# Part of the S5 output tables computed beside the projection that uses the input tables

### What is the reference?

```python
def s5_direction(u, lam_re, lam_im, log_dt, b_c, h0):
    lam = lax.complex(lam_re, lam_im)
    dt = jnp.exp(log_dt)[:, None]
    a_bar = jnp.exp(lam * dt)
    b_bar = ((a_bar - 1.0) / lam)[..., None] * b_c
    bu = jnp.einsum('gpc,blgc->blgp', b_bar, u.astype(jnp.complex64))
    bu = bu.at[:, 0].add(a_bar[None] * h0)
    _, h = lax.associative_scan(_lin_combine, (a, bu), axis=1)
    return h

def trunk_layer(x, cond, p, s5_re0, s5_im0, gla0):
    mod = jax.nn.silu(cond) @ p['w_mod'] + p['b_mod']
    shift, scale, gate = jnp.split(mod[:, None, :], 3, axis=-1)
    h = rmsnorm(x, p['norm_g']) * (1.0 + scale) + shift
    proj = h @ p['w_in']
    u_a, gate_a, q, k, v, gate_b, g_low, m_a, m_b = jnp.split(proj, _split_points(), axis=-1)
    y_a, s5_re, s5_im = s5_branch(u_a, p, s5_re0, s5_im0)   # y = Re(C (h_f + h_b)) + D u, GELU, GLU
    y_a = y_a * jax.nn.silu(gate_a)
    y_b, gla_s = gla_branch(q, k, v, g_low, p, gla0)
    y_b = y_b * jax.nn.silu(gate_b)
    merged = jax.nn.sigmoid(m_a) * (y_a @ p['w_pa']) + jax.nn.sigmoid(m_b) * (y_b @ p['w_pb'])
    x = x + gate * (merged @ p['w_o'])
    return x, s5_re, s5_im, gla_s
# two layers, D_MODEL 1024, 32 S5 groups of 16 channels with 64 complex states; a final RMSNorm
```

### What does the change do?

The order of each layer's tables is now: all eight blocks of `BtT` first, with the lag-0 product, then `GTc`. In layer 0 all eight `GTc` blocks, in layer 1 the last six (`NG = [0, 2]`), are computed by VectorE after the layer's norms, beside the projection and the state inputs. Their passes through TensorE and ScalarE are placed between steps of the projection, the state inputs and the gates (`IN_U`, `IN_X`, `IN_G`), in two PSUM banks of their own, so those stages turn over six banks instead of eight. All evictions of these two stages are ScalarE's; VectorE had half of them. Modulation blocks 0 to 7 of layer 0 are read by TensorE between the norms, and blocks 8 to 11 (the gate) behind the gates. ScalarE's copies of the states (`Eb`) are interleaved with the last gates, and `Bt` is loaded in four parts. Two copies on ScalarE keep the powers and C of layer 1 in buffers that outlive the merge. The diff, cut; tile placement and store and load helpers are left out.

```diff
+    NG = [0, 2]
...
+    def g_tiles(l, b):
+        t = TAB[l]
+        return (t.GTc[b % 2], t.Kb[b % 2]) if b < NG[l] else (GTp[b % 2], Kp[b % 2])
+    def g_reused(l, b):
+        return b >= 2 and (b - 2 < NG[l]) == (b < NG[l])
...
         if l + 1 < DEPTH:
+            for b in range(8, 12):
+                wblk("mod", l, b, w_mod_d, 8, b * 256, 256)
             for b in range(12):
                 wblk("mod", l + 1, b, w_mod_d, 8, b * 256, 256)
...
-    FRONT = [("x", 0), ("S", 1), ("n", 0), ("x", 1), ("S", 1), ("n", 1), ("S", 1), ("x", 2), ("S", 1), ("n", 2), ("x", 3), ("S", 1), ("n", 3), ("pm", 0), ("mod", 0), ("S", 1), ("h", 0),
-             ("S", 1), ("h", 1), ("S", 1), ("h", 2), ("S", 1), ("h", 3), ("S", 20), ("gate", 0)]
+    FRONT = [("m", 0), ("m", 1), ("x", 0), ("D", 0), ("n", 0), ("B", 0), ("m", 2), ("m", 3), ("x", 1), ("D", 1), ("n", 1), ("B", 1), ("m", 4), ("m", 5), ("x", 2), ("D", 2), ("n", 2), ("B", 2),
+             ("m", 6), ("m", 7), ("x", 3), ("mod", 0), ("D", 3), ("n", 3), ("h", 0), ("h", 1), ("B", 3), ("h", 2), ("h", 3), ("D", 4), ("D", 5), ("D", 6), ("D", 7)]
+    IN_U = [{0: [("B", 4, 0), ("B", 4, 1)], 3: [("B", 5, 0), ("B", 5, 1)], 7: [("B", 6, 0), ("B", 6, 1)], 11: [("B", 7, 0), ("B", 7, 1)], 15: [("Z", 0, 0)]},
+            {4: [("Z", 2, 0)], 5: [("Z", 2, 1)], 8: [("Z", 3, 0)], 9: [("Z", 3, 1)], 12: [("Z", 4, 0)], 13: [("Z", 4, 1)], 15: [("Z", 5, 0)]}]
+    IN_X = [{0: [("Z", 0, 1)], 2: [("Z", 1, 0)], 3: [("Z", 1, 1)], 6: [("Z", 2, 0)], 7: [("Z", 2, 1)], 12: [("Z", 3, 0)], 13: [("Z", 3, 1)]},
+            {0: [("Z", 5, 1)], 3: [("Z", 6, 0)], 4: [("Z", 6, 1)], 10: [("Z", 7, 0)], 11: [("Z", 7, 1)]}]
+    IN_G = [{1: [("Z", 4, 0)], 2: [("Z", 4, 1)], 5: [("Z", 5, 0)], 6: [("Z", 5, 1)], 9: [("Z", 6, 0)], 10: [("Z", 6, 1)], 13: [("Z", 7, 0)], 14: [("Z", 7, 1)]}, {}]
...
+        def gtc(b):
+            d = b % 2
+            if g_reused(l, b):
+                dve.wait_ge(s_tm, l, "Z", b - 2, 1)
+                dve.wait_ge(s_tgo[d], l, b - 2)
+            k0, ks = (1, 1) if d == 0 else (16, -1)
+            yield from table("GTc", b, g_tiles(l, b)[0], 16, k0, ks, t.Cc if b < NG[l] else Cck, 512, 0, True)
+        for b in range(8):
+            d = b % 2
+            if b >= 2:
+                dve.wait_ge(s_tm, l, "Bt", b - 2, 1)
+            k0, ks = (15, -1) if d == 0 else (0, 1)
+            yield from table("BtT", b, t.BtT[d], 16, k0, ks, t.bbar, 1024, d * 512, False)
...
+        for b in range(NG[l]):
+            yield from gtc(b)
+            yield "slot"
+        yield "late"
+        if l == 1:
+            s5_space(dve, l)
+            dve.wait_ge(s_ta, l, "keep")
+        for b in range(NG[l], 8):
+            yield from gtc(b)
...
+    def pe_b(l, b, i):
+        d = b % 2
+        pe.wait_ge(s_tv, l, "BtT", b)
+        if (l, b) == (0, NBF):
+            pe.wait_ge(s_mod, 0, "gs")
+        elif b >= 1:
+            pe.wait_ge(s_ta, l, "stg", b - 1, i)
...
+    def pe_z(l, b, i):
         t = TAB[l]
...
+        jq, d = b // 2, b % 2
+        gtc, zb = g_tiles(l, b)[0], z_banks(l, b)
+        pe.wait_ge(s_tv, l, "GTc", b)
+        if (b, i) == (0, 0):
+            pe.wait_ge(s_tv, l, "K0", 1)
+            if l == 0:
+                pe.wait_ge(s_ta, 0, "stg", 7, 1)
+        elif (b, i) != (NG[l], 0):
+            pe.wait_ge(s_ta, l, "K", b if i else b - 1, 1 - i)
+        p0, m0 = i * 64, d * 16
...
+    def act_z(l, b, i):
+        kb, zb = g_tiles(l, b)[1], z_banks(l, b)
+        act.wait_ge(s_tm, l, "Z", b, i)
+        if g_reused(l, b):
+            act.wait_ge(s_tko[b % 2], l, b - 2)
...
-            pe.wait_ge(s_mod, 0, "gate")
-            pe.wait_ge(s_ta, 0, "K", 7, 1)
+            pe.wait_ge(s_tv, 0, "K0", 1)
+            pe.wait_ge(s_ta, 0, "stg", NBF - 1, 1)
...
-            if s >= 8:
-                pe.wait_ge(s_uea if s % 2 == 0 else s_uev, l, s - 8)
+            if s >= 6:
+                pe.wait_ge(s_uea, l, s - 6)
...
+            pe_pieces(l, IN_U[l].get(s, []))
...
-        for s in range(0, 16, 2):
-            s_uea.inc(act.on(act.i.copy(u8_out(s), V(PS[s % 8], 512, 0, [[16, 32], [1, 16]])), s_um, l, s), l, s)
-        for gb in range(0, 8, 2):
-            s_utea.inc(act.on(act.i.copy(Ut[:, gb * 1024:(gb + 1) * 1024], PSB[gb][:, 0:1024]), s_utm, l, gb), l, gb)
-    def dve_u(l):
-        s5_space(dve, l)
-        for s in range(1, 16, 2):
-            s_uev.inc(dve.on(dve.i.tensor_copy(u8_out(s), V(PS[s % 8], 512, 0, [[16, 32], [1, 16]])), s_um, l, s), l, s)
-        for gb in range(1, 8, 2):
-            s_utev.inc(dve.on(dve.i.tensor_copy(Ut[:, gb * 1024:(gb + 1) * 1024], PSB[gb][:, 0:1024]), s_utm, l, gb), l, gb)
+        for s in range(16):
+            s_uea.inc(act.on(act.i.copy(u8_out(s), V(PS[s % 6], 512, 0, [[16, 32], [1, 16]])), s_um, l, s), l, s)
+            act_pieces(l, IN_U[l].get(s, []))
+        if l == 0:
+            bt_end(act, 0)
+        for gb in range(8):
+            s_utea.inc(act.on(act.i.copy(Ut[:, gb * 1024:(gb + 1) * 1024], PSB[gb % 6][:, 0:1024]), s_utm, l, gb), l, gb)
...
+            pe_pieces(l, IN_X[l].get(j, []))
...
-        for j in range(0, 16, 2):
+        for j in range(16):
             s_xea.inc(act.on(act.i.copy(x_out(j), x_in(j)), s_xm, l, j), l, j)
-    def dve_x_ev(l):
-        dve.wait_ge(s_utm, l, 7)
-        for j in range(1, 16, 2):
-            s_xev.inc(dve.on(dve.i.tensor_copy(x_out(j), x_in(j)), s_xm, l, j), l, j)
+            act_pieces(l, IN_X[l].get(j, []))
...
+        at = {27: [0], 28: [1], 30: [2], 31: list(range(3, 16))}
+        def state(i):
+            if i == 0:
+                for d in range(2):
+                    act.wait_ge(s_tgo[d], l, 6 + d)
             cur = CR if i == 0 else E[(i - 1) % 2]
             w = ("cr", 7) if i == 0 else ("two", i - 1)
             s_cc.inc(act.on(act.i.copy(V(Eb, RL, i * 64, [[1024, 8], [32 + (15 - 2 * i) * 64, 2], [1, 32]]), V(cur, 512, 0, [[1, 8], [256, 2], [8, 32]])), s_cv, l, "t2x", w, i), l, i)
+        for q in range(32):
+            o = (q // 4 % 4) * T + (q % 4) * 512
+            g = ya if q < 16 else yb
+            s_gae.inc(act.on(act.i.activation(g[:, o:o + 512], PS[q % 6][:], AF.Silu), s_gam, l, q), l, q)
+            act_pieces(l, IN_G[l].get(q, []))
+            for i in at.get(q, []):
+                state(i)
...
+            for b in range(8, 12):
+                pe_mod(l, b)
             for b in range(12):
                 pe_mod(l + 1, b)
...
+    def steps_at(q):
+        return (q + 1) * 3 // 4
+    AFTER = {3: [("K0",)]}
+    for n, (what, b) in enumerate([("B", b) for b in range(8)] + [("Z", b) for b in range(NG[1])]):
+        for i in range(2):
+            AFTER.setdefault(4 * n + 7 + 2 * i, []).append((what, b, i))
```

More of the change, by code:

```diff
@@ L188, in build @@
     XN = r("xn", 8 * 512, F32)
-    class Tab:
[L193 to L234, removed]
@@ L237, in among_gla, with __init__ @@
+    r = Region(219520)
+    apwk = r("apwk", 4 * 16 * NK, F32)
+    Cck = r("Cck", 512, F32)
+    bbk = r("bbk", 1024, BF16)
+    r = Region(208256)
+    GTp = [r("GTp%d" % i, 2048, BF16) for i in range(2)]
+    r = Region(193920)
+    g1, g2 = r("g1", 1024, F32), r("g2", 1024, F32)
+    r = Region(135552)
+    Kp = [r("Kp%d" % i, 1920, BF16) for i in range(2)]
+    class Tab:
+        def __init__(self, tag):
             W = 4 * 16 * NK
             b = lambda n, c, dt: r(n + tag, c, dt)
+            if tag == "_0":
+                r = Region(tab0_start)
+                self.K0, self.Dd, self.Cb, self.AA = b("K0", 512, BF16), b("Dd", 512, F32), b("Cb", 512, BF16), b("AA", 256, F32)
+                self.lam, self.ldt, self.Dcol = b("lam", 64, F32), b("ldt", 32, F32), b("Dcol", 32, F32)
+                self.Bc, self.th, self.lrd, self.zoh = b("Bc", 512, F32), b("th", 32, F32), b("lrd", 32, F32), b("zoh", 64, F32)
+                self.Ddg, self.p3 = b("Ddg", 512, F32), b("p3", 512, F32)
+                assert r.top <= 177536
+                r = Region(177536)
+                self.BtT = [b("BtT%d" % i, 2048, BF16) for i in range(2)]
+                self.stg = [b("stg%d" % i, 1024, BF16) for i in range(2)]
+                self.bbar = b("bbar", 1024, F32)
+                assert r.top <= 193920
+                r = Region(177536)
+                self.ang, self.sc, self.tA = b("ang", W, F32), b("sc", W, F32), b("tA", W, F32)
+                r = Region(193920)
+                self.tB, self.mag = b("tB", W, F32), b("mag", W // 2, F32)
+                r = Region(208256)
+                self.pos = [b("pos%d" % i, 4 * NP, F32) for i in range(3)]
+                self.apw, self.Cc, self.bbb, self.p1, self.p2 = apwk, Cck, bbk, g1, g2
+                self.q1 = self.q2 = self.GTc = self.Kb = None
+                return
@@ L606, in sp_tab_k0_store, with sp_aa, sp_bt_in, small_end @@
             s_tk0.inc(sp.i.dma_start(out=AP(TB_K[l], 240, [[32 * 496, 16], [496, 32], [1, 16]]), in_=V(TAB[l].K0, 512, 0, [[16, 32], [1, 16]], 0, 16)), l)
```

(237 more changed lines are left out.)

200 lines of the change are left out of this document (62 added, 138 removed).

### Where does the old version spend its time?

The page is one execution under the profiler, slowest core; times in us unless marked ns, Lnnn a source line. Parts: engine busy times, 40 slices in busy tenths (PEclk is TensorE's granted clock), DMA queues, the critical chain, the costliest instruction groups (busy, mean ns, idle before and its releaser), DMA issues.

```text
span 1550.8 us, 20906 instructions; the slowest of 8 cores (1536.8 to 1550.8 us)
## 1 busy us (share of the span) xinstructions
PE 1128.4 (73%) x7553; PEld 629.6 (41%) x7648; DVE 993.2 (64%) x1461; ACT 634.7 (41%) x1074; POOL 117.9 (8%) x175
## 2 busy tenths in 40 slices
PE   0224487937877676999899767926976678999995
PEld 0012276424443453444344356404443454444442
DVE  5989925984554677889976824984545564235455
ACT  2338313343656554233332643343656553222222
POOL 2016000020000002000000000000000000000000
PEclk9855579968998656999999979967998657999998
DMA  9926989394121210255649869201120300349114
GB/s 168 181 37 100 155 182 188 41 108 91 25 34 23 47 34 0 51 95 128 105 75 242 182 175 125 28 7 62 25 34 18 51 18 1 42 73 234 19 55 163
DMA packets 171316, 132.68 MB, mean 86 GB/s; under 512 B 52624, under 2 KB 145360, under 8 KB 170960
## 3 DMA queue, kind: packets, MB, share of 16 engines
q1 hardware_dynamic: 84656, 90.34, 23.1%
q0 software_dynamic: 86560, 41.00, 22.6%
HBM read 132.76 MB, written 39.55 MB: 111 GB/s over the span
## 4 chain that ended last, share of the span: by engine, by line
PE 55%; DVE 24%; ACT 9%; issue 8%; DMA 2%; another core or an unknown queue 0%; DVEq 0%; SPq 0%; ACTq 0%
PE ps L1745 11%; PE ps L1209 7%; PE ps L1803 6%; PE ps L1747 5%; PE ps L1060 4%; PE ps L1348 4%; PE ps L1341 4%; PE ps L741 2%; PE ps L1288 2%; DVE p L876 2%; DVE p L871 1%; PE ps L1115 1%; DVE E L1189 1%; DVE T L1160 1%; DVE T L1158 1%
## 5 line engine op out<-in xcount | busy, mean ns | idle before, releaser
L1745 PE MATMUL ps<-hT,wbf 128*128 128x512 bf16 x995 | 242.0, 385 | 24.1 <-DVE tAb L1777 10.5
L1760 ACT ACTIVATE sg<-ps 128x512 f32<-128x512 f32 x128 | 76.3, 597 | 257.9 <-PE ps L1747 247.9
L1745 PEld LDWEIGHTS ps<-hT,wbf 128*128 128x128 bf16 x1024 | 98.5, 99 | 145.2 <-issue 34.9
L1803 PE MATMUL ps<-mg,wbf 128*128 128x512 bf16 x502 | 114.5, 387 | 7.2 <-DVE mg L1778 4.7
L1209 PE MATMUL ps<-hT,wbf 128*128 128x512 bf16 x500 | 110.0, 379 | 2.6 <-issue 1.9
L496 POOL DMA_DIRECT2D wbf<-w_in x42 | 37.1, 888 | 821.1 <-PE ps L1747 336.4
L1773 DVE TENSOR_TENSOR mg<-sg,ps 128x512 bf16<-128x512 f32 x64 | 43.9, 686 | 81.4 <-ACT sg L1760 79.9
L741 PE MATMUL ps<-sq,onesD 128*128 128x512 bf16 x92 | 31.5, 490 | 68.1 <-ACT sq L736 68.0
L1803 PEld LDWEIGHTS ps<-mg,wbf 128*128 128x128 bf16 x512 | 50.6, 99 | 70.6 <-issue 13.1
L1777 DVE TENSOR_TENSOR tAb<-sg,ps 128x512 f32<-128x512 f32 x64 | 43.9, 687 | 52.7 <-ACT sg L1760 51.2
L1209 PEld LDWEIGHTS ps<-hT,wbf 128*128 128x128 bf16 x512 | 49.9, 98 | 62.2 <-issue 2.3
(11 more groups left out here) (232 smaller groups left out, 2173.0 us busy)
## 6 DMA issues: line engine op xcount, KB each, us to landing
wbf<-w_in POOLq DMA_DIRECT2D x32, 512.0 KB, 7.9
wbf<-w_mod POOLq DMA_DIRECT2D x24, 512.0 KB, 18.5
xt<-x SPq DMA_DIRECT2D x4, 2048.0 KB, 43.8
tb_gt<-GTc SPq DMA_DIRECT2D x16, 512.0 KB, 5.3
tb_bt<-stg SPq DMA_DIRECT2D x32, 256.0 KB, 3.1
Bt<-tb_bt SPq DMA_DIRECT2D x2, 4096.0 KB, 17.1
GT<-tb_gt SPq DMA_DIRECT2D x16, 512.0 KB, 5.2
xo<-x SPq DMA_DIRECT2D x4, 2048.0 KB, 21.0
```

The costliest lines, as they stand in the source:

```text
L1745: pe.i.matmul(b1[:], wm[:, kt, oc2 * 128:(oc2 + 1) * 128], hTs(kt, tt * 512, 512), start=(kt == 0), stop=(kt == 7))
L1760: s_ma.inc(act.i.activation(SG[q % 2][:], PS[(q % 2) * 2][:], AF.Sigmoid), l, part, b, oc2, tt)
L1803: mm = pe.i.matmul(PS[q % 6][:], wv[oc // 2][:, kt, (oc % 2) * 128:(oc % 2 + 1) * 128], mg[:, kt * T + tt * 512: kt * T + (tt + 1) * 512], ...
```

### How long did it take before?

| | |
|---|---|
| median of 3 runs | 1555.8 us (1551.13 to 1556.12) |
| profiled execution, slowest core | span 1550.8 us |
| TensorE matmul busy | 1128.4 us (73%) |
| VectorE busy | 993.2 us (64%) |
| ScalarE busy | 634.7 us (41%) |
| chain that ended last | PE 55%, DVE 24%, ACT 9%, issue 8%, DMA 2% |
| GT stores, 16, issue to landing | 5.3 us each |

### What was expected?

The prediction took VectorE's tables to bound layer 0's front and VectorE to be nearly full in the merge. It summed 1555.8 - 32 - 27 + 7 = 1504, then 1500 us for small waits; range 1474 to 1530.

### Did it help?

New time over old: 0.9625, so faster.

The kernel after the change took 1493.72 us (median of 4 runs, 1489.58 to 1503.21), the kernel before 1554.33 us in the same comparison: a ratio of 0.9625 with a 95% interval of 0.9589 to 0.9662, so 60.6 us less. The profiled execution spans 1490.0 us on its slowest core, against 1550.8. Some executions of these kernels run several per cent longer, at a lower granted clock on the cores of one die or of both, and the ratios leave those out.

The account below looks back on a forecast made before the run.

Parts of the forecast that it names:

- Layer 0 was bound by VectorE's tables, and the projection would start near 133 us: Layer 0's front: VectorE's tables hold the projection until 207.68 us; with C blocks beside it, it starts near 133.
- 7.3 us a block: VectorE's table blocks: six operations of 1.22 us each, 7.3 us with small gaps.
- VectorE doesn't gain the whole 73 us: Layer 0: two C buffers make block b wait for TensorE's pass over b-2; state chain starts near 220, 38 us earlier.
- the 258.8 of the prediction: Layer 0 before the change: time in us of the last input eviction, which the chain of S5 states follows.
- 62 us to the end of the state inputs: Layer 0: projection starts near 133 us, state inputs end about 195, with about 12 us of table pieces on TensorE.
- The wait that I named: Layer 0: VectorE's C block b waits for TensorE's pass over block b-2, placed among state inputs and first gates.
- The modulation blocks behind the gates give 6 us back: Layer 0, between gates and outputs: four more modulation blocks stream while DMA is busy, costing 6 us.
- The 32 us expected of layer 0: Layer 0 up to its outputs: chain 38 us earlier, 6 us given back to modulation blocks, leaving 32.
- The merge gives 27 us of 44, then TensorE bounds it: Merge of layer 0: six C blocks, 44 us of VectorE work, leave; TensorE then bounds it, so 27 us come back.
- Layer 1 loses 7 us: Layer 1's projection and state inputs: six C blocks and their TensorE pieces, with evictions on ScalarE, cost about 7 us.
- Some small waits at the merge's start take the sum from 1504 to 1500 us: Start of the merge: some small waits should also go, taking the forecast from 1504 to 1500 us.
- The way to the slow side (1559 us): C blocks, passes, stores and late modulation weights cancel layer 0's gain; layer 1 loses 30 against the merge's 27; slower 0.03.

### Why was the prediction right?

The prediction was 1500 us (1474 to 1530) against 1493.72 measured. The main cause of the 60.6 us is that VectorE's C tables (six operations, 7.5 us a block from start to start) left two places where the rest waited for them. Eight blocks left the front of layer 0, where VectorE alone set the start of the projection, and the outputs of layer 0 came 39.8 us earlier. Six left the merge before layer 1, which became 27.5 us shorter; 11.8 us of that are TensorE's own passes over these blocks. Layer 1 paid 7.9 us. With layer 0's blocks and their passes put back ahead of the projection the kernel took 1545.5 us (its outputs came 51.0 us later, 11 more than had been gained, as the modulation weights and a store held them up too), with layer 1's six put back into the merge, interleaved, 1507.8 us.

**Layer 0 was bound by VectorE's tables, and the projection would start near 133 us.** Right: 134.3 us after, 207.7 before. The eight blocks are some 59 of these 73 us. The Trainium skill, page "VectorE: DVE Perf Modes", section "The TRN2 errata", gives (N+151)/0.96 ns for an fp32 tensor_tensor, which for 1024 elements is an estimate of 1224 ns. The trace agrees: 1226 ns on average for the first product of a block in the kernel before. Two of the six operations of a block take only 1.14 to 1.15 us. The row that the prediction gives for its 7.3 us a block has that figure for one line, once in each of six blocks; that six operations of one block come to the same is chance, and from start to start a block takes 7.5 us.

**VectorE doesn't gain the whole 73 us, because a C block waits for TensorE's pass over the block two before it; recurrence near 220 us.** Right in kind, 5 us too early: it started at 225.2, and at 260.0 before (the 258.8 of the prediction is the first gate matmul). The first gate came 65.0 us behind the projection's start (51.1 before), where the prediction has 62 us to the end of the state inputs. The wait that I named was there (10.9 us). A second of the same kind, 10.1 us for a B buffer whose pass is placed inside the projection, was not in the sum.

**The modulation blocks behind the gates give 6 us back.** This step missed; nothing was given back: on all eight cores the recurrence and what follows took 91.3 or 91.4 us to the outputs. On the slowest core the last block was read at 310.9 us, and the outputs, waiting 5.4 us more for the last state copy, started at 316.5. The danger was real but had 5 us to spare: with the passes moved so that the recurrence started 5 us earlier, the outputs of four cores, the slowest among them, started 0.2 us behind the last modulation block and the kernel took 1495.3 us, no faster.

**Nothing was said of the recurrence's own length.** It fell: from its start to the outputs took 96.3 us before and 91.3 after. Before, it started with the gates, and VectorE waited once for ScalarE's copy of a state, which stood behind all gate evictions:

```profile
DVE E L1189 <- ACT Eb L1196: 5.2, 1, 5.2
```

Now it starts 26 us after the first gate, and this wait is gone. With the copies put behind the gates again the last gate eviction started at 263.4 us, ahead of the second half of the recurrence at 272.3, and layer 0 did not change (91.4 us); so here it was the later start and not the interleaving. The 32 us expected of layer 0 became 39.8: 6 us that were not given back and 5.0 of the shorter way to the outputs, less 3.2, as the recurrence came 34.8 us earlier and not 38.

**The merge gives 27 us of 44, then TensorE bounds it.** The size was right, 213.5 to 186.0 us, though no working was given for it, and so was the end: TensorE was busy 88.61 of 89.50 us in the first half. Of the way there the prediction told one part. TensorE's wait for VectorE's product fell from 10.5 us to 1.4 us and all its idle time by 13.2 us; the other half is TensorE's own work, 195.1 us before and 180.9 after, of which 11.8 are the passes over the six blocks. With the six blocks back, interleaved, the merge took 211.6 us.

**Layer 1 loses 7 us.** The net was right (+7.9), by luck in part, as the make-up was not. The six blocks cost 16 us: without them the way from projection to outputs took 139.8 us, with them 155.9. Most of that is TensorE's passes, not VectorE, which then waited 8.1 us for ScalarE's last eviction of a state input:

```profile
L1049 PE MATMUL ps<-GTp,bbk 64*16 64x240 bf16 x96 | 13.0, 281 | 0.9 <-ACT Kp L1059 0.9
DVE E L1196 <- ACT bufB L1166: 8.1, 1, 8.1
```

What hid it is 8 us of gain from the rest of the change: 3.8 to 4 us are the state copies among the gates (91.9 us from first gate to outputs, 95.9 with the copies behind the gates), and 4.6 us lie between projection and gates (52.3 before, 47.7 without C blocks). The second part holds the evictions on ScalarE alone and their six banks; these were not separated. It isn't that TensorE takes the parts of `Bt` as they land, since the runs of 47.7 us waited for all four at once. 4.2 of the 4.6 us are idle time of TensorE at the state inputs, 7.8 us before and 3.6 then, and the trace doesn't show what ended the 7.8.

**Some small waits at the merge's start take the sum from 1504 to 1500 us.** No run tests this term. The stages that the prediction doesn't name became 1.4 us shorter together; what came on top of its sum is mainly the 7.8 us more of layer 0.

**The way to the slow side (1559 us) was that the passes, the stores and the modulation weights eat up layer 0's gain.** They didn't, but none of the three was free: passes held VectorE for 10.1 and 10.9 us in the kernel after, and with the C blocks ahead of the projection, the store of a C buffer held VectorE for 9.1 us and the weights held the outputs until 367.5 us.

### What carries over to other kernels?

Count where VectorE is the last to finish, not its total: its work fell by 2.6% here and the time by 3.8%, because the same table blocks ran beside work of TensorE and not ahead of it. Count also what the moved work brings along for the other engines: six blocks are 44 us of VectorE, but 12 of the 27.5 us that left the merge and most of the 16 us that layer 1 paid are TensorE's passes over them. And with two buffers, the place of the consumer's pass in TensorE's program is a wait of VectorE: the same blocks in another order, with their passes and stores, made the merge 20 us longer.

### What did the runs show of the hardware?

A store issued at 51.4 us, while the input tiles were still loading through the same queue, took 30.77 us to land, against a median of 3.8 us for these stores. In the chain of waits of the kernel after:

```profile
51.40 30.77 DMA tb_bt<-stg
83.32 3.52 ACT sq L766
```

It cost nothing in the end: before the change the third norm's squares started at 82.90 us. The Trainium skill, page "DMA: Bandwidth & Descriptors", section "Queues, rings and completion order", says that each SDMA engine consumes a ring's descriptors in ring order. By that rule the store stands behind the loads, and the trace is in line with it. But it doesn't single it out: between 40 and 90 us the DMA engines were busy to 9 tenths or more nearly throughout, and weight blocks that GpSimd issued then, through another queue, took 25.6 us to land against a median of 8.3 us. No run here put the store on another queue.

The outputs of layer 0 still start at a low clock. TensorE is busy 6.22 of the 50.5 us before them, at a granted clock of 0.51, near the lower of its two levels (1.2 of 2.4 GHz). The first four output matmuls take 1.01 us, as they did before the change, and the four that start at 322.40 us take 0.54 us.
